# Four places for rounded weight slabs and three landing places for loads, in place of three and five

## What was changed

`HL` goes from 3 to 4 and `RAW` from 5 to 3. A place of `raw` holds 4 KB in each partition, and so does one of `hi` and one of `lo`, so the three tiles together keep their 44 KB. A fourth slab is split ahead of the first matmuls on both engines.

```diff
-RAW = 5
-HL = 3
+RAW = 3
+HL = 4
...
             split(2)
             for k in range(4, KD):
                 square("mix1", k, xT[:, k, x_])
+            split(3)
             act.wait_ge(sem("con_landed"), 16)
             prime(0, ACT.Sqrt)
...
             split(1)
             split(2)
+            split(3)
 
             k = step(dve.tensor_tensor(cols8[:, 0, :], pc("norm_final", 0, 8), pc("norm_final", 0, 8), ALU.mult))
```

## The computation

```python
def reference(x, ...):
    x = first_block(x, ...)      # in-projection, attention + SSD + pool mixers, out-projection, SwiGLU
    return second_block(x, ...)  # modulated by c and c_ctx

def second_block(x, c, ctx, c_ctx, w_ada, b_ada, ...):
    mod_x = split(silu(c) @ w_ada + b_ada, 9)       # 1024 x 9216 weights, one vector
    mod_c = split(silu(c_ctx) @ w_ada + b_ada, 9)
    xs = ffn_half(x, ...); cs = ffn_half(ctx, ...)  # SwiGLU, hidden 2816, both streams
    y = token_mixer(...)                            # long convolution + differential attention
    xs = xs + gate * rmsnorm(y)
    return ffn_half(xs, ...)                        # SwiGLU again
```

## Baseline

| | before |
| --- | --- |
| time, median of 3 (range) | 1343.45 us (1342.16 to 1344.9) |
| time of the profiled execution | 1343.85 us |
| its span | 1342.0 us |
| TensorE matmul busy | 1277.1 us, 95% |
| VectorE busy | 879.1 us, 66% |
| ScalarE busy | 585.5 us, 44% |
| granted TensorE clock | 0.99 |
| read from HBM | 210.66 MB, 158 GB/s over the span |

### Its profile

The page is one execution under the profiler, slowest core; times in us unless marked ns, Lnnn a source line. Parts: engine busy times, 40 slices in busy tenths (PEclk is TensorE's granted clock), DMA queues, the critical chain, the costliest instruction groups (busy, mean ns, idle before and its releaser), DMA issues. The chain is left out here.

```text
span 1342.0 us, 20045 instructions
## 1 busy us (share of the span) xinstructions
PE 1277.1 (95%) x8074; PEld 1132.1 (84%) x8074; DVE 879.1 (66%) x1370; ACT 585.5 (44%) x924; POOL 114.3 (9%) x110
## 2 busy tenths in 40 slices
PE   6988899998999999999999989999899999999997
PEld 5888799997988888887886888778678998999986
DVE  5875688786698777744334994358766666655544
ACT  6654445544432223223333552246334745544443
POOL 2031101101100000001141240001000000000000
PEclk9998899999999999999999999999999999999999
DMA  7443477763466578853232252233223345455552
GB/s 269 142 142 112 132 247 242 247 222 126 138 197 194 191 236 294 291 188 102 88 132 87 81 171 94 94 100 121 79 80 94 126 143 172 142 186 178 186 190 92
DMA packets 59691, 213.00 MB, mean 159 GB/s; under 512 B 6560, under 2 KB 7584, under 8 KB 59344
## 3 DMA queue, kind: packets, MB, share of 16 engines
q1 hardware_dynamic: 58080, 205.55, 46.6%
q0 software_dynamic: 1232, 5.44, 1.2%
q10 hardware_dynamic: 288, 0.75, 0.2%
HBM read 210.66 MB, written 1.05 MB: 158 GB/s over the span
## 5 line engine op out<-in xcount | busy, mean ns | idle before, releaser
L1123 DVE TENSOR_TENSOR lo<-raw,hi 128x1024 fp32r<-128x1024 f32 (+1 forms) x320 | 397.7, 1243 | 322.2 <-ACT hi L580 321.9
L1862 PE MATMUL ps<-nh,hi 128*128 128x256 f32 (+1 forms) x1848 | 577.7, 313 | 30.5 <-DVE lo L1123 17.1
L1863 PE MATMUL ps<-nh,lo 128*128 128x256 f32 (+1 forms) x1848 | 568.5, 308 | 0.0
L1864 PE MATMUL ps<-nl,hi 128*128 128x256 f32 (+1 forms) x1848 | 568.1, 307 | 0.0
L580 ACT ACTIVATE hi<-raw 128x1024 fp32r<-128x1024 f32 (+1 forms) x320 | 334.0, 1045 | 439.2 <-PE ps L1864 336.4
L1862 PEld LDWEIGHTS ps<-nh,hi 128*128 128x128 f32 x1848 | 356.7, 193 | 63.1 <-DVE lo L1123 21.8
L1863 PEld LDWEIGHTS ps<-nh,lo 128*128 128x128 f32 x1848 | 357.3, 193 | 16.2 <-issue 0.7
L1864 PEld LDWEIGHTS ps<-nl,hi 128*128 128x128 f32 x1848 | 356.9, 193 | 15.3
L1862 PE MATMUL ps<-H,hi 128*128 128x256 f32 (+1 forms) x352 | 120.8, 343 | 5.8 <-DVE lo L1123 5.8
L1864 PE MATMUL ps<-H,hi 128*128 128x256 f32 (+1 forms) x352 | 118.9, 338 | 0.0
L1863 PE MATMUL ps<-H,lo 128*128 128x256 f32 (+1 forms) x352 | 118.8, 338 | 0.0
(11 more groups left out here) (369 smaller groups left out, 1275.0 us busy)
## 6 DMA issues: line engine op xcount, KB each, us to landing
raw<-in_up SPq DMA_DIRECT2D x132, 512.0 KB, 3.8
raw<-in_in SPq DMA_DIRECT2D x86, 512.0 KB, 3.3
raw<-in_w_ada SPq DMA_DIRECT2D x72, 512.0 KB, 4.6
raw<-in_down SPq DMA_DIRECT2D x54, 512.0 KB, 3.3
raw<-in_down SPq DMA_DIRECT2D x16, 384.0 KB, 3.4
raw<-in_out SPq DMA_DIRECT2D x8, 512.0 KB, 3.3
raw<-in_hy_out SPq DMA_DIRECT2D x8, 512.0 KB, 3.3
raw<-in_da_out SPq DMA_DIRECT2D x8, 512.0 KB, 3.3
```

Of the source, the lines that this page charges most:

```text
L1123: dve.tensor_tensor(lo[:, h, 0:w], raw[:, r, 0:w], hi[:, h, 0:w].bitcast(F32), ALU.subtract).then_inc(lo_done, 1)
L1862: mm(o, hi[:, h, wk], x_hi, start=first, stop=False)
L1863: mm(o, lo[:, h, wk], x_hi, start=False, stop=False)
L1864: return mm(o, hi[:, h, wk], x_lo, start=False, stop=last)
```

## On the chip

Change in run time: +0.41%.

| | before | after |
| --- | --- | --- |
| time, median of 9 runs (range) | 1343.45 us (1342.16 to 1344.9) | 1348.94 us (1347.3 to 1351.68) |
| ratio, 95% interval | | 1.0041 (1.0032 to 1.005) |
| time of the profiled execution, its span | 1343.85, 1342.0 us | 1349.76, 1347.9 us |

A forecast was written before the change was run, and what follows sets the result against it. The prediction took TensorE to bound the kernel, with only its waits for slab remainders open to change. From 1343.45 us it took 6.5 us off, added 4 us for late up2 and 1 us for up1: about 1342 us, range 1334 to 1352 us.

The forecast's parts named there:

- The change can touch only TensorE's waits for remainders: Whole kernel: only TensorE's waits for a slab's remainder can change, 22.9 us in all.
- TensorE's first wait, 11.2 us, stays: At the first load: 11.2 us of the 22.9 us of remainder waits is unaffected by the change.
- A fourth rounded slab removes 6 to 7 us of the 11.7 us: Mainly 250 to 400 us, where VectorE is late with the next slab: 6 to 7 us of waits removed.
- Late in the second block's up-projection (up2): Late up2, 16 slabs with two extra loads each: deficit 17.6 us, lead covers 13.8 us, about 4 us stall left.
- the sum: Late up2, per slab: 4.0 us issue to rounding, 1.1 to remainder, 1.2 remainder, 0.2 to issue: 6.5 us.
- 1 us for up1: First block's up-projection: 1 us allowed as the cost of three landing places, since fewer extra loads ride there.
- Nothing was put down for down1: First block's down-projection: the prediction's sum had no term for a loss there.
- the stretch where the fourth rounded slab was forecast to help: Between 250 and 400 us, holding 6.5 us of remainder waits, where VectorE has other work in between.
- The strongest way to slower: up2: lead already spent when two extra loads per slab begin, most of 17.6 us stalls TensorE, time 1353 us.
- the chance of 0.35 that stood on slower: Whole kernel: chance 0.35 of slower by over 0.2%, beside 0.40 faster and 0.25 within 0.2%.

## Looking back

### Why the kernel became slower, and where the prediction failed

The changed kernel took 1348.94 us instead of 1343.45 us. The main cause: with three landing places in place of five, weight loads come late in the stages where `w_ada` loads ride in the same ring, above all in the first block's up-projection (up1, where each matmul of a slab runs over 256 columns, and one extra load comes to three slabs) and the start of its down-projection (down1). A load is issued only when the third entry before it has been used up. Where an extra load stands in between, a slab's load waits for the remainder of the slab two before (the part that VectorE writes after ScalarE has rounded), and in the longest case 7.7 us passed from that remainder to its own, while TensorE takes 5.8 us for two slabs. ScalarE's waiting for loads between 160 and 275 us went from none among the listed waits to 59.8 us. TensorE lost 5.4 us in up1 and 3.7 us in down1. With only the 16 extra loads of these two stages left out (of 72; the modulation then holds other numbers), and all of VectorE's products kept, the same three landing places and four rounded slabs took 1337.61 us instead of 1348.94 us; the kernel before, with the same loads left out, took 1344.46 us instead of 1343.72 us. So the fourth rounded slab is a gain (13.8 us at three landing places, with or without those loads), and the landing places that pay for it cost more (19.0 us at three rounded slabs).

The prediction, step by step:

- *The change can touch only TensorE's waits for remainders.* Wrong: a wait for a sine in down1 grew from at most 1.1 us to 4.6 us, and the granted clock fell to 0.51 with it.
- *TensorE's first wait, 11.2 us, stays.* Right: 11.3 us after.
- *A fourth rounded slab removes 6 to 7 us of the 11.7 us of other waits for remainders.* Right in mechanism and, where loads keep up, in size: with the 16 early extra loads left out, these waits are 24.1 - 11.4 = 12.7 us with five places and three rounded slabs and 16.8 - 11.4 = 5.4 us with three and four, 7.3 us less. In the changed kernel they only went from 11.7 to 8.2 us, and 2.0 us won in the mixed projections before the second block's keys (k2) were lost again at the first slab of k2 (1.9 us), where TensorE waits for its other operand in any case (waits for `nl`, the remainder of the activations: 6.2 us before, 7.8 us after). The term also left out that the fourth slab covers late loads: at three landing places it was worth 13.8 us.
- *Late in the second block's up-projection (up2), with two extra loads per slab, a slab takes 6.5 us to come round against TensorE's 5.4 us, a lead of three slabs covers most of it, and 4 us remain.* Right in mechanism, too large: rounding started at 576.95 and, three slabs on, at 594.68 us, 5.9 us for a slab. Two of these three loads were rounded 3.3 us after their issue and one 4.1 us, where the sum took 4.0 us for each. The lead, the time by which a slab's remainder is ready before TensorE is through with the slab ahead of it, fell from 11.9 us (the sum had 13.8) to nothing over 13 slabs, 4.0 us of it at the first, and TensorE lost 1.9 us. ScalarE's timeline of the changed kernel:

```profile
576.95 1.06 ACT L580 ACTIVATE hi<-raw 128x1024 fp32r<-128x1024 f32 x1 [4.57 <-DMA raw<-in_up]
582.61 1.06 ACT L580 ACTIVATE hi<-raw 128x1024 fp32r<-128x1024 f32 x1 [4.60 <-DMA raw<-in_up]
...
589.03 1.06 ACT L580 ACTIVATE hi<-raw 128x1024 fp32r<-128x1024 f32 x1 [4.35 <-DMA raw<-in_up]
...
594.68 1.06 ACT L580 ACTIVATE hi<-raw 128x1024 fp32r<-128x1024 f32 x1 [4.60 <-DMA raw<-in_up]
```

- *1 us for up1, where fewer extra loads ride.* This is the step that failed. It went by the number of extra loads and left out that TensorE is through with a slab of up1 in 2.88 us, not 5.4. Per microsecond of TensorE's time up1 asks for four fifths as much: the trace of before had 229 GB/s in 150 to 250 us, against 286 GB/s late in up2. Three slabs are 8.6 us of TensorE's time here, not 16.3, and the lead that up1 really had was 2.4 us at slab 6. The term measured 5.4 us.
- *Nothing was put down for down1.* It lost 3.7 us, by a way that the sum of waits for remainders does not show: a slab's split stands ahead of the filter's arithmetic in VectorE's program, so a late load made TensorE wait 4.6 us for a sine. By slab 7 down1 had lost 7.4 us, and it won 3.6 us back by its end, in the stretch where the fourth rounded slab was forecast to help; with three landing places and three rounded slabs it lost 7.1 us and won back 0.3 us.
- *The strongest way to slower was a lead already spent when the pairs begin in up2, 1353 us.* It did not happen: with one extra load per slab the lead grew, from 4.5 us at slab 4 of up2 to 11.9 us at slab 15, and was 11.9 us at slab 27. The loss came earlier. So the chance of 0.35 that stood on slower came in by another way than the one it was argued from.

The forecast was 1342 us and leaned to faster; 3.2 us ahead of up1's extra loads were indeed won, and 5.4 + 3.7 + 1.9 us were lost after it.

The Trainium skill, Perfetto Trace Analysis, section Optimization Strategy, says that the same gap repeating for a stretch on the engine that should be saturated can mean too little room for the next tile. The trace agrees in part: there were too few places, but the repeating gap stood on ScalarE (34 waits for loads in up1), and TensorE, the engine that should be saturated, showed only four waits, 3.5 us, in the same stretch.

What is not split further: of the 5.9 us by which the span grew, 2.4 us are idle time of TensorE and 3.5 us are longer busy time. How the busy time divides is not shown; the mean granted clock is 0.99 in both kernels.

### What to carry to other kernels

A ring of landing places must be sized for its densest stage in time, not for its mean and not for its most loads per tile: compare the time from a place being freed to the next entry in it being used up with what the consumer takes for as many tiles. Here that was up to 7.7 us against 5.8 us in a stage that looked light. When buffers are traded between two stages of a pipeline, time both halves alone: here one was worth 13.8 us and the other cost 19.0 us.

### What was not expected of the hardware

During TensorE's wait of 4.6 us in down1, from 299.5 to 304.1 us, the granted clock fell to half. Busy time by stretch of the changed kernel (length, PE, PEld, DVE, ACT, POOL, clock, DMA share, GB/s):

```profile
290.00:302.00 12.00, 9.46 (x75) 8.74 (x73) 9.07 (x15) 4.90 (x5) 0.00 (x0) 1.00 0.73 245
302.00:309.00 7.00, 4.93 (x21) 4.17 (x22) 5.73 (x12) 2.31 (x3) 0.00 (x0) 0.51 0.45 142
309.00:320.00 11.00, 10.76 (x87) 10.23 (x86) 7.15 (x14) 4.51 (x8) 0.00 (x0) 1.00 0.40 128
```

From 302 to 309 us it is 0.51, the lower of the two levels (1.2 GHz); the matmuls after the wait start 0.21 us apart, and 0.12 us apart from 309 us on. In the kernel before TensorE waited no more than 1.1 us at a time for that stage's sines, and the clock of the same slabs stayed at 1.00. With three landing places and three rounded slabs the wait was 4.8 us, and the clock 0.50 from 305.6 to 312.4 us. The kernel before had a slow stretch too, later in down1: 0.50 from 321.4 to 324.8 us, after waits for remainders of up to 2.3 us; the changed kernel had none there. So a wait can cost more than its length: at slab 7 of down1 the changed kernel fell 6.0 us further behind, with a wait of 4.6 us in it. A load of 512 KB also had no one time: 3.3 us in the median for the weights of the input projections, 4.3 us in the median in up1, and 5.4 us for one slab of up1 whose place was freed late. Fifteen of the sixteen parts in which that load reports its landing were there by 233.06 us, 3.6 us after its issue; the last came at 234.80 us.
